# A decoder layer with attention and pooling heads: the pooling map multiplied into the output weight, and the order of VectorE's and ScalarE's work around it

## The chip, the cores and the metric

One core of a Trainium2 chip. The metric is the device time of one execution in microseconds, the median of several; lower is better.

## The reference, cut to what matters

The layer has 2048 tokens, width 1024, all in float32.

```python
hn = rmsnorm(h, g_attn_norm); z = hn @ w_in            # q 512, k 128, v 128, u 512 columns
a = sliding_window_sink_attention(rms(q), rms(k), v, sinks, rel_bias)   # 8 heads, window 128
# pooling heads: 4 groups of 128 channels, trailing mean over 2/4/8/16 tokens minus the token
outs.append((c - lag) / cnt - ug[:, :, g])
y = jnp.einsum('bsgc,gcd->bsgd', pooled, w_pool)
m = y.reshape(B, S, POOL_WIDTH) * pool_scale
h = h + jnp.concatenate([a, m], axis=-1) @ w_out
hn = rmsnorm(h, g_ffn_norm); h = h + (silu(hn @ w_gate) * (hn @ w_up)) @ w_down
h = h + sigmoid(rmsnorm(h, g_ple_norm) @ w_ple_gate) * (p @ w_ple_proj)
```

## The kernel before

Every product of two float32 matrices is made of three TensorE products of parts: a high part (a copy rounded to the matmul's type, made by ScalarE) and a low part (the rest, made by VectorE): high x high, high x low, low x high. Activations lie with features on the partitions, in four tiles of T = 512 tokens. One TensorE instruction makes 128 x 512 outputs, most accumulate in one of eight PSUM banks.

Each engine runs a program of its own, in an order written out by hand; semaphores join them. Weights come as panels of 128 x 1024. SP loads panel i once panel i-2 is split, ScalarE and VectorE make its parts (split), TensorE uses it. The sections are z0, z1, o0, z2, o1, z3, o2, o3: z_section(t) multiplies tile t by w_in in 20 halves, out_section(t) multiplies by w_out in 16 halves; a half is 12 products of 512 columns. The attention of tile s is hosted: its steps (scores, softmax, transposes of the probabilities in L2366, attend in L2388) are put behind halves of later sections by the table HOST, tile 0 in z1, tile 1 in o0 and z2, tile 2 in o1 and z3, tile 3 in o2. GpSimd makes the pooling sums, VectorE the mean (pool_mean), ScalarE and GpSimd its parts, and pool_y multiplies them by the map w_pool[g], by halves POOL_Z, POOL_O2 and POOL_O3; pool_y_hi and pool_y_rest scale the result and make its parts again. Beside the hosted step VectorE has row work in the same half: copy_u (pooling inputs from PSUM), qk_mean (sums of squares for the heads' norms), normalise2 (the FFN norm's scaling).

The table of the position bias is made at the start: a row of 383 per head (band) is written to DRAM 128 times (band_rows, spread_band) and read with a step one shorter than the row (load_bias), on GpSimd's queue.

After them come, twice (half = 0, 1), the FFN in 11 pairs of columns c by 7 products o (a two-by-two block scheme with 7 products for 8; ffn_beat(half, c, o)), the down projection, and the late rows: two ple_section(g), first the projection of p, then the gate. In the FFN's first pair the operands a0 to a6 (a_part_hi, a_rest, a_sums) and the weights' ring parts are still made, and in half 0 the last tile's norm (squares on ScalarE, add_squares on GpSimd, turn_squares and turn_rstd on TensorE). In the late rows norm3_hi and norm3_lo make the gate's input, copy_proj takes the projection out of PSUM, and square_late squares the second tile for its norm.

Of the kernel before, what the change touches and what calls it, by code (L numbers as in the profile page):

```python
# [29 lines left out]
BAND = 3 * P - 1  # L30
T = 512
# [79 lines left out]
def build(nc, x, p, w_in, w_out, g_attn, g_q, g_k, sinks, rel_bias, w_pool, pool_scale, g_ffn,  # L111
# [5 lines left out]
    scratch = nc.dram_tensor("band_rows", (NQ, P * BAND), F32, kind="Internal")  # L117
    h1_d = nc.dram_tensor("h1_T", (NT, P, KC, T), F32, kind="Internal")
    w_split = nc.dram_tensor("w_split", (SPLIT_END - KEPT_FROM, 2, P, PANEL), F32, kind="Internal")
    hnT_d = nc.dram_tensor("ffn_in_T", (NT, P, KC, T), F32, kind="Internal")  # L120
    hid_d = nc.dram_tensor("hidden_T", (2, 2, 2, FPAIRS, P, T), F32, kind="Internal")

    ctx = ExitStack()
    with ctx:
# [34 lines left out]
        kT_hi = sb("kT_hi", [P, (NB + 1) * P], RING0, F32R)  # L159
        wide_hi = sb("wide_hi", [P, KC, T], WIDE, F32R)  # L160
# [62 lines left out]
        sq_last = sb("sq_last", [P, 2, T], WIDE)  # L223
        acc_last = sb("acc_last", [P, T], WIDE + 4)
# [9 lines left out]
        def sb_small(name, shape):  # L234
# [61 lines left out]
        level, edged, pooled, pool_hi, pool_lo, y_done, y_hi, y_lo, u_carried = (  # L296
            sem("pool_level"), sem("pool_edge"), sem("pooled"), sem("pool_hi"), sem("pool_lo"),
            sem("pool_y"), sem("pool_y_hi"), sem("pool_y_lo"), sem("u_carried"))
# [71 lines left out]
        def pool_bank(s, g):  # L370
            return bank[(7 if g == 3 else 6) if s == NT - 1 else g % 2]
# [19 lines left out]
        def table(j):  # L391
            return bass.AP(scratch, j * PAIRS * P * BAND + P - 1,
                           [[BAND - 1, P], [P * BAND, PAIRS], [1, 2 * P]])

# [88 lines left out]
        def _(sp):  # L483
# [38 lines left out]
            def out_panel(c):  # L522
# [5 lines left out]
                return rows(w_out, 2 * r, 2 * r + 2, cols)  # L528
# [40 lines left out]
            def load_a(half, which):  # L569
# [13 lines left out]
                elif which == 2:  # L583
                    if half:
                        sp.wait_ge(panel_used, ple_at(1))
                    else:
                        sp.wait_ge(y_done, 16)
# [143 lines left out]
            for c in range(10):  # L731
# [297 lines left out]
        def _(act):  # L1029
# [345 lines left out]
            def ffn_section(half):  # L1375
                if half:
                    ring_part_hi(1, 1)
# [1357 lines left out]
```

## Time and profile before

| | |
|---|---|
| time, median of 3 | 2083.85 us (2082.37 to 2085.76) |
| the profiled execution | 2085.43 us; its span, first to last instruction, 2083.5 us |
| TensorE busy, mean granted clock | 2019.9 us, 97% of the span; 0.993 |
| VectorE, ScalarE, GpSimd busy | 1376.5 us (66%), 899.8 us (43%), 406.1 us (19%) |
| DMA | 293.27 MB, 141 GB/s over the span |

Busy time of TensorE counts overlapping records once. A clock of 1 is 2.4 GHz and 0.5 is 1.2 GHz. Releasers are inferred from semaphores; "issue" says that the profile shows no engine whose work ended the wait.

### The profile page before, as it was taken

Reading aid. Unit: us, or ns where it says so; the run is one execution under the profiler, and the core shown is the slowest. Engines: PE = TensorE matmul, PEld = TensorE weight load, DVE = VectorE, ACT = ScalarE, POOL = GpSimd, SP = SyncE. Lnnn points to the kernel's source line nnn. Section 1 sums busy time; section 2 is a strip of 40 time slices with the busy share of each in tenths; the row PEclk is TensorE's granted clock in tenths of the full one; section 3 lists DMA queues with packets and bytes.
Section 4 is the critical chain, followed back from the end, with each engine's and each line's share of the span. In section 5 each row is a group of like instructions: output and inputs, shape, how many; then the busy total and the mean of one; then the engine's idle time right before and its main releaser. Section 6 shows DMA issues by size and latency. Waiting matters only on the chain.

```text
span 2083.5 us, 26115 instructions
## 1 busy us (share of the span) xinstructions
PE 2019.9 (97%) x9546; PEld 1668.4 (80%) x9546; DVE 1376.5 (66%) x1920; ACT 899.8 (43%) x1460; POOL 406.1 (19%) x510
## 2 busy tenths in 40 slices
PE   8898999999999999999999999999999999999998
PEld 6687787877778888888888878788888888888787
DVE  4586574667687565565888755966556566987663
ACT  4385662747433333333333543533333333334542
POOL 4444545645230000000000220000000000001310
PEclk9999999999999999999999999999999999999999
DMA  7657556473943322324825128632232328352143
GB/s 191 188 178 232 202 189 228 156 257 102 348 132 112 106 71 68 109 66 157 315 60 167 29 58 217 166 107 71 75 102 66 97 84 291 126 165 68 41 131 101
DMA packets 197034, 293.27 MB, mean 141 GB/s; under 512 B 16299, under 2 KB 117588, under 8 KB 195628
## 3 DMA queue, kind: packets, MB, share of 16 engines
q1 hardware_dynamic: 171520, 211.92, 33.4%
q0 software_dynamic: 22976, 79.19, 11.1%
q8 instruction: 76, 1.25, 0.3%
q10 hardware_dynamic: 2412, 0.50, 0.1%
q14 instruction: 50, 0.41, 0.1%
HBM read 224.43 MB, written 68.69 MB: 141 GB/s over the span
## 4 chain that ended last, share of the span: by engine, by line
PE 84%; DVE 5%; DMA 4%; issue 3%; ACT 3%; POOL 1%; SPq 0%; ACTq 0%; DVEq 0%; POOLq 0%
PE bank L2584 13%; PE bank L2588 13%; PE bank L2586 13%; PE bank L2621 7%; PE bank L2622 7%; PE bank L2623 7%; PE bank L2284 4%; PE bank L2285 4%; PE bank L2286 4%; PE bank L2260 2%; PE bank L2261 2%; PE bank L2262 2%; DMA w_parts<-w_split 1%; PE bank L2353 1%; DMA raw<-in_w_ple_gate 1%
## 5 line engine op out<-in xcount | busy, mean ns | idle before, releaser
L2584 PE MATMUL bank<-a_hi,ring_hi 128*128 128x512 f32 x1232 | 481.3, 391 | 6.6 <-issue 5.4
L2586 PE MATMUL bank<-a_lo,ring_hi 128*128 128x512 f32 x1232 | 480.6, 390 | 0.0
L2588 PE MATMUL bank<-a_hi,ring_lo 128*128 128x512 f32 x1232 | 480.4, 390 | 0.0
L2584 PEld LDWEIGHTS bank<-a_hi,ring_hi 128*128 128x128 f32 x1232 | 231.6, 188 | 56.7 <-issue 6.6
L2586 PEld LDWEIGHTS bank<-a_lo,ring_hi 128*128 128x128 f32 x1232 | 231.7, 188 | 48.1
L2588 PEld LDWEIGHTS bank<-a_hi,ring_lo 128*128 128x128 f32 x1232 | 231.7, 188 | 48.1
L2621 PE MATMUL bank<-d_hi 128*128 128x512 f32 x616 | 240.1, 390 | 0.0
L2623 PE MATMUL bank<-d_hi,d_lo 128*128 128x512 f32 x616 | 240.0, 390 | 0.0
L2622 PE MATMUL bank<-d_lo,d_hi 128*128 128x512 f32 x616 | 239.9, 389 | 0.0
L1373 ACT ACTIVATE d_hi<-keep 128x1024 fp32r<-128x1024 f32 x132 | 139.8, 1061 | 201.9 <-PE bank L2623 184.9
L1997 DVE TENSOR_TENSOR d_lo<-keep,d_hi 128x1024 fp32r<-128x1024 f32 x132 | 164.1, 1245 | 52.9 <-ACT d_hi L1373 52.8
L970 POOL DMA_DIRECT2D hidden_T<-hid x88 | 47.6, 541 | 759.5 <-DVE hid L1946 739.9
L1288 ACT ACTIVATE ring_hi<-raws 128x1024 fp32r<-128x1024 f32 x80 | 84.7, 1058 | 224.6 <-PE bank L2588 211.9
L1910 DVE TENSOR_TENSOR ring_lo<-raws,ring_hi 128x1024 fp32r<-128x1024 f32 x80 | 97.7, 1222 | 100.6 <-ACT ring_hi L1288 100.6
L1547 DVE TENSOR_TENSOR w_lo<-raw,w_hi 128x1024 fp32r<-128x1024 f32 x68 | 86.8, 1276 | 111.7 <-ACT w_hi L1042 111.3
L2623 PEld LDWEIGHTS bank<-d_hi,d_lo 128*128 128x128 f32 x616 | 115.7, 188 | 24.2
L2621 PEld LDWEIGHTS bank<-d_hi 128*128 128x128 f32 x616 | 115.6, 188 | 24.0
L2622 PEld LDWEIGHTS bank<-d_lo,d_hi 128*128 128x128 f32 x616 | 115.7, 188 | 23.7
L817 POOL TENSOR_TENSOR acc<-acc,sq 128x512 f32<-128x512 f32 x66 | 101.9, 1544 | 114.3 <-ACT sq L1049 109.8
L1910 DVE TENSOR_TENSOR ring_lo<-t,ring_hi 128x1024 fp32r<-128x1024 f32 x63 | 79.4, 1260 | 66.9 <-ACT ring_hi L1288 66.9
L1042 ACT ACTIVATE w_hi<-raw 128x1024 fp32r<-128x1024 f32 x68 | 71.7, 1055 | 117.1 <-PE bank L2286 67.2
L1288 ACT ACTIVATE ring_hi<-t 128x1024 fp32r<-128x1024 f32 x63 | 66.5, 1056 | 115.1 <-DVE t L1896 115.1
(263 smaller groups left out, 3904.5 us busy)
## 6 DMA issues: line engine op xcount, KB each, us to landing
w_parts<-w_split POOLq DMA_DIRECT2D x88, 512.0 KB, 4.9
hidden_T<-hid POOLq DMA_DIRECT2D x88, 256.0 KB, 2.3
raws<-in_w_gate SPq DMA_DIRECT2D x80, 256.0 KB, 4.7
raws<-in_w_up SPq DMA_DIRECT2D x80, 256.0 KB, 5.0
keep<-hidden_T SPq DMA_DIRECT2D x66, 256.0 KB, 3.6
raw<-in_w_ple_gate SPq DMA_DIRECT2D x64, 256.0 KB, 4.2
keep<-in_w_down SPq DMA_DIRECT2D x44, 256.0 KB, 4.3
other<-hidden_T SPq DMA_DIRECT2D x44, 256.0 KB, 7.1
```

The lines of the kernel that those rows point to most:

```text
L817: nc.gpsimd.tensor_tensor(into[:, :], slots[:, 0, :] if j == 1 else into[:, :], slots[:, j % 2, :], ALU.add).then_inc(acc_done, 1)
L1288: nc.scalar.activation(ring_of(half, m)[0][:, :, :], ring_source(half, m), ACT.Copy).then_inc(ring_hi_done, 1)
L1373: nc.scalar.activation(d_hi[s % SLOTS][:, :, :], down_pair(s)[0], ACT.Copy).then_inc(d_hi_done, 1)
L1547: nc.vector.tensor_tensor(panel_lo(i), panel_raw(i), panel_hi(i).bitcast(F32), ALU.subtract).then_inc(lo_done, 1)
L1910: nc.vector.tensor_tensor(lo[:, :, :], ring_source(half, m), hi[:, :, :].bitcast(F32), ALU.subtract).then_inc(ring_lo_done, 1)
L1997: nc.vector.tensor_tensor(d_lo[s % SLOTS][:, :, :], down_pair(s)[0], d_hi[s % SLOTS][:, :, :].bitcast(F32), ALU.subtract).then_inc(d_lo_do ...
L2584: mm(dst[:, :], wh[:, g, cols], a_hi[o][:, k, :], start=fresh and k == 0, stop=False, skip_group_check=True)
L2586: mm(dst[:, :], wh[:, g, cols], a_lo[o][:, k, :], start=False, stop=False, skip_group_check=True)
L2588: ins = mm(dst[:, :], wl[:, g, cols], a_hi[o][:, k, :], start=False, stop=k == 3, skip_group_check=True)
L2621: mm(dst, wh[:, cols], ah, start=fresh and k == 0, stop=False, skip_group_check=True)
L2622: mm(dst, wh[:, cols], al, start=False, stop=False, skip_group_check=True)
L2623: ins = mm(dst, wl[:, cols], ah, start=False, stop=k == FPAIRS - 1, skip_group_check=True)
```

## The change

It multiplies the map into the weight: w_out's rows 512 to 1023 are scaled by pool_scale, and for each group multiplied from the left by w_pool[g] (whose transpose the host now passes). That is 24 products in z0 (mix_rows, behind halves 13 to 16), whose results ScalarE copies and GpSimd stores to DRAM (w_mixed); the panels of w_out's pooling rows are read from there. The pooled means' parts then go straight into the output product. The raw rows are loaded by four DMAs of 512 KB that ScalarE issues in half 7. ScalarE, VectorE and GpSimd wait for mixed_stored in half 1 of z1, SP ahead of the first output panel.

The band's rows are written 32 times (BAND_COPIES) in half 8 instead of 128 times in half 10, and the bias is read in eight DMAs on SP's queue, behind z0's panels.

VectorE: in hosted halves of the z sections rows_beside (normalise2, copy_u, qk_mean) now stands behind the hosted step, half 19 excepted; the panel split stands ahead of the norm_lo of z1's half 0; the block-0 qk_normalise moves from half 8 to half 3 of o0 and o1. The first FFN pair has an order of its own, first_beat; the squares of the last tile come before it (four in half 13 of o3, four at its start), in the buffers sq and acc. In the late rows of each half split(ple+2) and copy_proj come between the norm3_hi, ahead of square_late; VectorE's split(ple+2) likewise. In front of the first chunk's norm_hi in o0 and o1 ScalarE waits for the z panels of the next tile; waits on y_lo become waits on pool_lo.

The diff, cut to its core:

```diff
+BAND_COPIES = 32
+BIAS_LOADS = 2 * (P // BAND_COPIES)
...
-POOL_Z, POOL_Z_COPY = {14: (0,), 16: (1,), 17: (2,), 18: (3,)}, {15: (0,), 17: (1,), 18: (2,), 19: (3,)}
-POOL_O2, POOL_O2_COPY = {9: (0,), 13: (1,), 15: (2,)}, {9: (0,), 13: (1,), 15: (2,)}
-POOL_O3, POOL_O3_COPY = {0: (3,)}, {0: (3,)}
+POOLED_HI_AT, POOLED_LO_AT = {10: 0, 11: 1, 12: 2, 13: 3}, {11: 0, 12: 1, 13: 2, 14: 3}
+POOLED_AT, POOLED_COPY_AT = {13: 0, 14: 1, 15: 2, 16: 3}, {14: 0, 15: 1, 16: 2, 17: 3}
+POOLED_STORE_AT = {16: (0, 1), 17: (2,), 18: (3,)}
...
+        def mixed_bank_of(g, e):
+            return bank[((4, 6), (7, 5))[g % 2][e]]
...
+                    if c == 0:
+                        sp.wait_ge(mixed_stored, 16 * NPOOL)
                     load(OUT_AT[t] + c, out_panel(c))
...
-                return rows(w_out, 2 * r, 2 * r + 2, cols)
+                return rows(w_mixed[:, :], 2 * r - 4, 2 * r - 2, cols)
...
+            def load_bias():
+                sp.wait_ge(band_stored, 32)
+                for at in range(0, P, BAND_COPIES):
+                    for j in range(2):
+                        sp.dma_start(bias[at:at + BAND_COPIES, :, j, :], table(j, at)).then_inc(bias_landed, 16)
...
+            load_bias()
             for t in range(NT - 1):
                 for c in range(10):
                     load_z(t + 1, c)
...
+                    if t == 0 and half == 8:
+                        spread_band()
...
-                    if t == 0 and half == 10:
-                        spread_band()
-                    if t == 0 and half == 13:
-                        load_bias()
...
+            def store_mixed(g):
+                pool.wait_ge(mixed_copied, 2 * g + 2)
+                pool.dma_start(w_mixed[g * P:(g + 1) * P, :], mixed[g][:, :]).then_inc(mixed_stored, 16)
...
-            def pool_y_hi(s, g):
...
+            def pooled_rows_hi(g):
+                if g == 0:
+                    act.wait_ge(consts, CONSTS + 16 * NPOOL)
+                nc.scalar.activation(wo_hi[g][:, :], wo_raw[g][:, :], ACT.Copy,
+                                     scale=scale_sb[:, g:g + 1]).then_inc(wp_hi_done, 1)
+
+            def copy_mixed(g):
+                for e in range(2):
+                    act.wait_ge(mixed_bank, 2 * g + e + 1)
+                    nc.scalar.activation(mixed[g][:, e * T:(e + 1) * T], mixed_bank_of(g, e)[:, :],
+                                         ACT.Copy).then_inc(mixed_copied, 1)
...
+                        for g in range(NPOOL):
+                            act.dma_start(wo_raw[g][:, :], w_out[QW + g * P:QW + (g + 1) * P, :]).then_inc(consts, 16)
...
                     for b in COPY_Q_AT[t > 0].get(half, ()):
                         copy_q(t, b)
+                    if t == 0 and half in POOLED_HI_AT:
+                        pooled_rows_hi(POOLED_HI_AT[half])
                     if half == SPREAD1_AT + 1:
                         copy_spread1(t)
+                    if t == 0 and half in POOLED_COPY_AT:
+                        copy_mixed(POOLED_COPY_AT[half])
...
+                        if k == 0:
+                            act.wait_ge(panel_used, Z_AT[t + 1] + 10)
...
                         if half == 13:
                             ring_part_hi(0, 0)
+                            for k in range(4):
+                                act.wait_ge(out_added, 24 + k + 1)
+                                square(NORM2[3], k, h_last[:, k, :], sq)
...
-                for b in range(NB):
-                    norm3_hi(g, b)
+                norm3_hi(g, 0)
+                norm3_hi(g, 1)
+                split(ple + 2)
+                norm3_hi(g, 2)
+                for b in range(3):
+                    copy_proj(g, 0, b)
+                norm3_hi(g, 3)
+                copy_proj(g, 0, 3)
...
-            def pool_y_rest(s, g):
-                dve.wait_ge(y_hi, 4 * s + g + 1)
...
+            def pooled_rows_lo(g):
+                dve.wait_ge(wp_hi_done, g + 2)
+                nc.vector.scalar_tensor_tensor(out=wo_lo[g][:, :], in0=wo_raw[g][:, :],
...
+            def rows_beside(t, half):
+                if t >= 2 and half in SCALE2_AT:
+                    normalise2(t - 2, SCALE2_AT[half])
+                for g in U_COPY_AT[t > 0].get(half, ()):
+                    copy_u(t, g)
+                if half in QK_MEAN_AT.get(t, {}):
+                    qk_mean(t, QK_MEAN_AT[t][half])
...
+                    if half == 19 or not late:
+                        rows_beside(t, half)
...
                     hosted("z", t, half, Z_AT[t] + half // 2 + 1 if half % 2 == 0 and late else None)
+                    if half < 19 and late:
+                        rows_beside(t, half)
...
+            def first_beat(half, o):
+                q = FPAIRS * half
+                n = OPS * q
+                if o == 0:
+                    t_sum(half, 0, 0)
+                    t_sum(half, 0, 1)
+                    ring_part_lo(half, 2)
+                    if half == 0:
+                        a_rest(0, 3)
+                if o == 1:
+                    ring_part_lo(half, 3)
+                    t_sum(half, 0, 2)
+                    t_sum(half, 0, 3)
+                if o == 2:
+                    ring_part_lo(half, 4)
+                    a_rest(half, 4)
+                    if half == 0:
+                        sum_squares(NORM2[3], bank[6])
+                    a_sums(half, 3)
+                if o == 3:
+                    a_sums(half, 4)
+                    a_rest(half, 5)
+                    ring_part_lo(half, 5)
+                if o == 4:
+                    sum_with(q, 0, bank[1], bank[4], n + 1)
+                    a_rest(half, 6)
+                    ring_part_lo(half, 6)
...
+                    if half == 0:
+                        dve.wait_ge(acc_done, 7 * NORM2[3] + 7)
+                    hidden(4 * q, cg[:, :], cu[:, :])
+                if o == 5:
+                    sum_with(q, 1, bank[2], bank[5], n + 3)
+                    ring_part_lo(half, 7)
...
+                    hidden(4 * q + 1, cg[:, :], cu[:, :])
+                if o == 6:
+                    dve.wait_ge(product, 2 * (n + 5) + 2)
+                    hidden(4 * q + 2, bank[0][:, :], bank[3][:, :])
+                    ring_part_lo(half, 8)
...
-                        if half == 8:
+                        if half == 3:
                             qk_normalise(t + 1, 0)
...
-            def pool_y(s, g):
...
+            def mix_rows(g):
+                pe.wait_ge(wp_lo_done, g + 2)
+                if g == 0:
+                    pe.wait_ge(kvcopied, NB)
+                elif g >= 2:
+                    pe.wait_ge(mixed_copied, 2 * g - 2)
+                for e in range(2):
+                    dst, cols = mixed_bank_of(g, e), slice(e * T, (e + 1) * T)
+                    mm(dst[:, :], wp_hi[:, g, :], wo_hi[g][:, cols], start=True, stop=False)
+                    mm(dst[:, :], wp_hi[:, g, :], wo_lo[g][:, cols], start=False, stop=False)
+                    mm(dst[:, :], wp_lo[:, g, :], wo_hi[g][:, cols], start=False, stop=True
+                       ).then_inc(mixed_bank, 1)
...
                         turn_squares(NORM1[0], acc, bank[7])
                     if t == 0 and half == 17:
-                        pe.wait_ge(kvcopied, 2)
+                        pe.wait_ge(mixed_copied, 2 * NPOOL)
                         turn_squares(NORM1[1], acc, bank[5])
+                    if t == 0 and half in POOLED_AT:
+                        mix_rows(POOLED_AT[half])
...
-                            if b < 2:
-                                pe.wait_ge(y_lo, 4 * t + 3 + b)
...
                     if e == 0 and r >= 2 and part == 0:
-                        pe.wait_ge(y_lo, 4 * t + 2 * r - 2)
+                        pe.wait_ge(pool_lo, 4 * t + 2 * r - 2)
...
-                            if half == 0 and c == 0 and (o, g) == (4, 0):
-                                turn_squares(NORM2[3], acc_last, bank[6])
-                            if half == 0 and c == 0 and (o, g) == (6, 1):
+                            if half == 0 and c == 0 and (o, g) == (1, 1):
+                                turn_squares(NORM2[3], acc, bank[6])
+                            if half == 0 and c == 0 and (o, g) == (4, 1):
                                 turn_rstd(NORM2[3], bank[7])

```

## Rows read from the trace of the kernel before

**Rows 1.** the page, busy time of an engine: us, share of the span, instructions.
```profile
PE 2019.9 (97%) x9546; PEld 1668.4 (80%) x9546; DVE 1376.5 (66%) x1920; ACT 899.8 (43%) x1460; POOL 406.1 (19%) x510
```

**Rows 2.** TensorE's waits: whom it waited for, us in total, times, longest.
```profile
PE bank L2260 <- DVE w_lo L1547: 12.0, 2, 10.2
PE bank L2284 <- ACT proj_first L1405: 10.3, 2, 5.2
PE bank L2301 <- DVE w_lo L1547: 6.4, 1, 6.4
PE bank L2584 <- issue: 5.4, 3, 2.3
PE bank L2366 <- issue: 4.8, 5, 1.9
PE bank L2388 <- issue: 4.2, 3, 1.6
PE bank L2284 <- DVE mix_lo L1765: 3.0, 2, 1.8
PE bank L2327 <- DVE qkn L1624: 2.4, 1, 2.4
```

**Rows 3.** windows: stretch, length, each engine's busy us (instructions), TensorE's clock, DMA share, GB/s.
```profile
68.10:73.10 5.00, 5.00 (x12) 3.94 (x13) 0.58 (x1) 0.00 (x0) 4.82 (x4) 0.50 0.41 107
203.40:206.40 3.00, 3.00 (x10) 2.42 (x9) 2.40 (x6) 1.08 (x3) 0.34 (x1) 0.52 0.97 281
594.60:599.00 4.40, 4.40 (x12) 3.42 (x13) 4.40 (x2) 0.00 (x0) 3.12 (x2) 0.61 0.00 0
1224.20:1230.40 6.20, 6.16 (x15) 4.85 (x16) 2.20 (x2) 5.19 (x9) 1.37 (x2) 0.51 0.19 42
...
650.00:700.00 50.00, 50.00 (x222) 41.44 (x221) 31.02 (x35) 17.53 (x24) 2.70 (x6) 1.00 0.35 104
30.00:45.00 15.00, 15.00 (x105) 13.98 (x105) 7.02 (x12) 7.51 (x12) 8.05 (x7) 1.00 0.81 212
140.00:170.00 30.00, 26.90 (x157) 21.76 (x156) 25.45 (x60) 21.50 (x53) 18.19 (x20) 1.00 0.42 130
```

**Rows 4.** timeline of TensorE around one pool_y: start us, us, instruction.
```profile
158.65 0.48 PE L2445 MATMUL bank<-mix_hi,wp_hi 128*128 128x512 f32 x1
...
159.43 0.40 PE L2301 MATMUL bank<-wide_hi,w_hi 128*128 128x512 f32 x1
```

**Rows 5.** timelines of ScalarE, GpSimd, TensorE before panel 9, and DMA issues.
```profile
62.62 1.06 ACT L1042 ACTIVATE w_hi<-raw 128x1024 fp32r<-128x1024 f32 x1 [6.84 <-DMA raw<-in_w_in]
...
61.59 1.57 POOL L1007 DMA_DIRECT2D bias<-band_rows  x2 [4.45 <-DMA band_rows<-band]
...
68.10 0.77 PE L2301 MATMUL bank<-wide_hi,w_hi 128*128 128x512 f32 x1 [6.36 <-DVE w_lo L1547]
...
band_rows<-band POOLq DMA_DIRECT2D x1, 1532.0 KB, 14.1
```

**Rows 6.** timeline of VectorE in z1, halves 16 and 17, before a softmax step.
```profile
160.35 0.69 DVE L1589 TENSOR_TENSOR u<-bank,spread 128x512 f32<-128x512 f32 x1
160.96 0.81 DVE L1607 TENSOR_REDUCE qss<-qk_sq 128x10 f32<-128x640 f32 x1
161.69 0.74 DVE L1765 SCALAR_TENSOR_TENSOR mix_lo<-bank,scale_sb,mix_hi 128x512 fp32r<-128x512 f32 x1
```

**Rows 7.** timelines of VectorE and GpSimd in the first FFN beat.
```profile
591.11 3.38 DVE L1874 TENSOR_TENSOR a_lo<-a_raw,a_hi 128x2048 fp32r<-128x2048 f32 x1
...
607.53 2.29 DVE L1874 TENSOR_TENSOR a_lo<-a_raw,a_hi 128x2048 fp32r<-128x2048 f32 x1 [0.79 <-ACT a_hi L1265]
...
589.25 8.61 POOL L817 TENSOR_TENSOR acc_last<-acc_last,sq_last 128x512 f32<-128x512 f32 x4 [5.31 <-ACT sq_last L1049]
```

**Rows 8.** timelines of GpSimd and ScalarE at the start of the late rows.
```profile
1219.51 6.20 POOL L817 TENSOR_TENSOR acc<-acc,sq 128x512 f32<-128x512 f32 x4 [10.34 <-ACT sq L1049]
...
1223.52 2.04 ACT L1405 ACTIVATE proj_first<-bank 128x512 f32<-128x512 f32 x4
```

More of the change, by code:

```diff
@@ L295, in build @@
             sem("attn_hi"), sem("attn_lo"))
-        level, edged, pooled, pool_hi, pool_lo, y_done, y_hi, y_lo, u_carried = (
+        level, edged, pooled, pool_hi, pool_lo, u_carried = (
             sem("pool_level"), sem("pool_edge"), sem("pooled"), sem("pool_hi"), sem("pool_lo"),
-            sem("pool_y"), sem("pool_y_hi"), sem("pool_y_lo"), sem("u_carried"))
+            sem("u_carried"))
+        mixed_bank, mixed_copied, mixed_stored = (
+            sem("pool_out_banks"), sem("pool_out_copied"), sem("pool_out_stored"))
         outp, out_added, h1_stored, h_landed = (
@@ L1220, in out_section @@
                         split(OUT_AT[t] + half // 2 + 1)
-                    for g in {2: POOL_O2_COPY, 3: POOL_O3_COPY}.get(t, {}).get(half, ()):
-                        pool_y_hi(3, g)
                     if t < 2 and half in CHUNK_AT:
@@ L1326, in ffn_beat @@
                     ring_part_hi(half, m)
+                if c == 0 and o == 3:
+                    a_part_hi(half, 6)
                 if o == 0 and c:
@@ L1377, in ffn_section @@
                     ring_part_hi(1, 1)
+                else:
+                    for k in range(4, KC):
+                        act.wait_ge(out_added, 24 + k + 1)
+                        square(NORM2[3], k, h_last[:, k, :], sq)
                 for c in range(FPAIRS):
@@ L1380, in ffn_section @@
                         ffn_beat(half, c, o)
-                        if c == 0 and half == 0 and o < 4:
-                            if o == 0:
-                                act.wait_ge(panel_used, ROW_PANELS)
-                            for k in (2 * o, 2 * o + 1):
-                                act.wait_ge(out_added, 24 + k + 1)
-                                square(NORM2[3], k, h_last[:, k, :], sq_last)
                         if c == FPAIRS - 1 and o >= 5:
@@ L1456, in ple_section @@
                     split(ple + 1)
-                split(ple + 2)
-                if not second:
+                    split(ple + 2)
+                    for b in range(NB):
+                        copy_proj(g, 0, b)
+                else:
                     for j in range(4, KC):
                         square_late(g + 1, j)
-                for b in range(NB):
-                    copy_proj(g, 0, b)
                 for e in range(2):
@@ L1808, in z_section @@
                         norm_lo(11, x1[:, 3, :])
+                    if half in Z_SPLIT_AT[t > 0] and not late and (t or half < 19):
+                        split(Z_AT[t] + Z_SPLIT_AT[t > 0][half])
                     if t == 1 and half == 0:
@@ L1811, in z_section @@
                             norm_lo(8 + k, x1[:, k, :])
-                    if half in Z_SPLIT_AT[t > 0] and not late and (t or half < 19):
-                        split(Z_AT[t] + Z_SPLIT_AT[t > 0][half])
                     if t == 0 and half == 6:
@@ L2128, in ple_section @@
                     split(ple + 1)
-                    split(ple + 2)
-                else:
                     split(ple + 2)
@@ L2507, in z_section @@
                         turn_rstd(NORM1[t], bank[3])
-                    if t:
-                        for g in POOL_Z.get(half, ()):
-                            pool_y(t - 1, g)
             def out_section(t):
@@ L2535, in out_section @@
                               behind_first=put_off("o", t, half), before=free)
-                    for g in {2: POOL_O2, 3: POOL_O3}.get(t, {}).get(half, ()):
-                        pool_y(3, g)
                     if t < 2 and half == SUM1_AT:
```

130 lines of the change are left out of this document (46 added, 84 removed).

## The prediction, made before the result was known

> **What bounds the kernel now.** I read the page first. TensorE is busy for 2019.9 us, 97% of the span of 2083.5 [rows 1], so the time is TensorE's work plus 63.6 us in which it stands, plus what the work loses at the lower clock. Second, the view of TensorE's waits, which says where those 63.6 us lie and who ended each wait; [rows 2] has its large rows. Third, windows of single stretches: in the steady stretch 222 matrix products of 512 columns fill 50 us, 0.225 us each, which is the price of one here (the 390 ns of a record overlap). Behind the long waits the granted clock falls to 0.5 (1.2 instead of 2.4 GHz): 12 products take 5.0 us behind the wait of 6.4, 15 take 6.2 us behind that of 5.2 [rows 2, 3]. So a wait that goes gives back its length and the slow stretch behind it. Last, the timeline of each engine before each wait, for what stood in front of the instruction that TensorE needed.
>
> **The change, part by part.** The profiled execution took 2085.4 us (span 2083.5); the median of the plain runs is 1.6 us under it. I sum against the profiled one and take 1.6 off at the end.
>
> *The pooling map's products go.* pool_y ran 16 times, three products each; one takes 0.78 us from its first product to the next foreign one [rows 4], 16 x 0.78 = 12.5 us of TensorE. The copies pool_y_hi and pool_y_rest go with them (the latter 0.74 us each on VectorE, [rows 6]). What comes is mix_rows, 24 products of 512 columns: 24 x 0.225, and some 0.09 at each of four changes of operand, 5.8 us, all in the first z section, halves 13 to 16.
>
> *They land in front of the 6.4 us wait.* Half 17 waits for panel 9. ScalarE got it from DMA at 62.6 after 6.8 us of idleness [rows 5], while the table of band rows was being written, 1532 KB, 14.1 us to landing [rows 5]; VectorE's share of panel 9 then stood behind a reduction that waited for GpSimd, which sat 4.45 us before the bias loads from the same table [rows 5]. The change writes a quarter of the table (32 copies instead of 128), earlier, and moves the bias loads to SP's queue. TensorE went on at 68.1 [rows 5]; it now comes to panel 9 at 68.1 - 6.4 + 5.8 = 67.5, so the wait would be nearly gone without any faster DMA, and the slow stretch of 5.0 us with 12 products gives back 5.0 - 12 x 0.225 = 2.3 us. Net: -6.4 - 2.3 + 5.8 = -2.9. The other work (four ScalarE scalings of 1.06 us as its w_hi [rows 5], eight copies of 0.5 as the proj copies [rows 8], four VectorE steps of 2 x 0.74) lies on engines with room: ScalarE and VectorE were busy 7.5 and 7.0 of 15 us [rows 3]; without that cover it would be 14 us, in front of the panels' splits. On SP's queue the eight bias loads stand behind panel 9 and ahead of panels 10 and 11, whose need is over 10 us later; on GpSimd's the stores stand ahead of powers_qk, needed at half 19. Unmeasured is the extra traffic: 2.1 MB of raw rows on ScalarE's queue at 31 us, when DMA already moved 212 GB/s with a share of 0.81 [rows 3]. Bounds: 0 if it fits into gaps, 2.1 MB / 212 GB/s = 9.9 us of delay to panels 6 and 7 if it goes first, less some 5 us that those are early (each is asked for two panels ahead, 2 x 24 x 0.225 = 10.8 us, of which landing and splitting use about half). I take 1 us. The new waits on mixed_stored, on three engines and on SP's queue at half 1 of z1, cost nothing while the last of four stores, begun near 69, lands before 67.5 + 48 x 0.225 = 78.3; later, each us holds up the attention's first step. ScalarE's new waits (panel_used at the first chunk, acc_T before the u3 copy) and the pool_lo waits in place of y_lo name work that is long done by my walk: 0.
>
> The Trainium skill ("DMA: Bandwidth & Descriptors", Issuing engines are not separate DMA queues) says that DMAs of all issuing engines run on the same 16 engines and interleave. That speaks against the loads from ScalarE's queue; by it the sum would have some 5 us here where I take 1. It is a rival below.
>
> *The split ahead of norm_lo.* In z1, half 0, VectorE made four norm_lo and then the panel's low part, for which TensorE waited 12.0 - 10.2 = 1.8 us [rows 2]. The panel's part now comes first: -1.8. The four have until half 4.
>
> *qk_normalise at half 3 of the output section.* TensorE waited 2.4 us for qkn [rows 2], and the clock fell after: 10 products and transposes in 3.0 us [rows 3], 1.4 too many. The inputs are ready since z1. Both go: -3.8.
>
> *The hosted attention step first.* Before the longest of attend's three waits (1.6 us, near 164), VectorE did copy_u 0.69, qk_mean 0.81 and pool_y_rest 0.74 ahead of the softmax step [rows 6]: 2.2 us ahead of a chain that TensorE waits for. Of this kind are the three waits of attend (4.2 us), those on the pooled low part (3.0, as pool_y_rest is gone), and 0.7 of the 4.8 us before the transposes of the probabilities [rows 2]; the rest of the 4.8 has add_out, pool_mean or slow copies in front, which stay. Sum 7.9. But VectorE is busy 25.5 of 30 us in 140 to 170 [rows 3] and its deferred work must fit behind, so I take 80%: -6.3. For the same reason not all of the 12.5 us arrives: where TensorE comes sooner to a step of VectorE and ScalarE it waits. I give back a quarter, +3.1. Bounds: 0 and all 12.5. GpSimd's squares_qk waits for the later qk_mean, and behind it on its queue stand the sink's return and the part loads; these are needed several halves later.
>
> *The first FFN beat.* TensorE waited 5.4 us there with "issue" as releaser [rows 2] (4.4 in half 0, 1.0 in half 1), and slow matmuls follow: 12 in 4.4 us, 1.7 too many [rows 3]. In front of it VectorE does a_rest in 3.38 us, while an undisturbed one takes 2.29 [rows 7], beside GpSimd's four additions of 8.61 us [rows 7]. The change puts the a_rest and ring parts ahead of sum_with and hidden, and squares and additions before the beat. I walk the new order: ring part 5 is ready near 598, TensorE wants it at 598; a_rest(6) ends near 602, the cg sum near 604.5, wanted at 604. So half 0 keeps about 1 us: -(4.4 + 1.7) + 1 = -5.1, and half 1 -1.0.
>
> The Trainium skill ("GPSIMD Engine Reference", 8. Key points) says that GpSimd shares SBUF interfaces with VectorE and contends with VectorE instructions of two SBUF inputs. By it the moved additions now slow the low part and two t_sums at 571 to 578 instead, some 3 x 1.1 us; that is the 1 us I keep, and without it the sum would be -6.1. The trace agrees: 3.38 against 2.29 us [rows 7].
>
> *The start of the late rows.* Twice TensorE waits for proj copies, 10.3 us in all [rows 2], each with a slow stretch, 15 products in 6.2 us, 2.8 too many [rows 3]: 2 x (5.15 + 2.8) = 15.9. The copies stood on ScalarE behind four squares paced by GpSimd's additions (6.20 us from 1219.5; the copies start at 1223.5, [rows 8]). They now come before the squares, which start some 0.8 us later. What is late next: TensorE finishes the first gate panel at 1224.2 - 5.2 + 24 x 0.225 = 1224.4; the additions end at 1219.5 + 0.8 + 6.2 = 1226.5, turn_squares waits for them, and the next panel's split stands behind the fourth square. So 2.4 us of wait return (1226.5 + 0.35 for the transposes against 1224.4), and 0.5 at turn_rstd, whose sum and powers now follow a late split. Gain 2 x (7.95 - 2.9) = -10.1. Whether so short a wait lowers the clock is open; behind the one of 2.4 in [rows 2] it fell: up to 1.5 us each, and I take none of it.
>
> Sum: -12.5 - 2.9 + 1.0 - 1.8 - 3.8 - 6.3 + 3.1 - 5.1 - 1.0 - 10.1 = -39.4. Profiled 2085.4 - 39.4 = 2046.0; less 1.6, 2044.4.
>
> **Rivals.**
> *The raw rows crowd the first panels.* For: DMA share 0.81 there. Against: the band rows' 1532 KB shrink to 383 and leave soon after. Panels late by 9.9 - 5 = 5 us, and with the clock's 2.3 behind it: 7 instead of 1, 2050.
> *VectorE takes the attention waits back.* For: 25.5 of 30 us busy. Against: it had 4.5 us left even there, and loses 16 x 0.74 us of pool_y_rest. Then neither the 6.3 nor another half of the 12.5 arrives: 2044.4 + 6.3 + 6.2 = 2057.
> *The late rows' wait only moves.* The squares and the split behind them cost as much as the copies did: 2044.4 + 10.1 = 2054.5.
> *More comes than I counted.* Nothing is given back (3.1), all 7.9 arrive, no us is lost to the panels: 2044.4 - 3.1 - 1.6 - 1.0 = 2039; with no return of the late wait (5.8) 2033.
> *Slower.* The row work deferred behind the hosted step makes a round trip in every hosted half 12 to 19 of three z sections: qk_mean, GpSimd's squares, the sink's return and the exponentials wait for each other. It costs 24 halves times the trip; from 39.4 / 24 = 1.6 us on it eats all, and a trip of 3 us gives 2044 + 72 = 2116. For: the queues do cross so. Against: the sink's return is wanted only four steps later.
> *No change:* every reordered wait stays, as something else ends it at the same time, and only the products count, with the start 5 us late: 12.5 - 5.8 - 5 = 1.7, 2082.
>
> **Numbers.** Forecast 2044.4, chance 0.48; first rival 0.11; VectorE 0.13; late rows 0.08; more 0.14; slower 0.03; none 0.03. Range 2032 to 2059, which takes in all but the last two and some of the spill. A change under 0.2% (4.2 us) a measurement of this kernel cannot tell from none. Faster 0.95, same 0.02, slower 0.03.
>
> **What would show it.** TensorE's products fall by 24. No wait and no low clock near 62 to 73 and 203; none of L1765's line; waits of attend under 1 us in sum; in the late rows a wait of 2 to 3 us before turn_squares in place of 5.2 before the gate; at most 1 us in the first beat. I am wrong if TensorE waits near 45 to 55 us for panel 6 or 7, or if the waits of attend and of the transposes grow together with VectorE's use.

## The result, and the profile after

The change brings 2067.24 us (median of 4, 2064.23 to 2069.11) against 2083.17 us for the kernel before: ratio 0.992, 95% interval 0.9903 to 0.9938, or 15.9 us. The profiled execution gained 19.9 us of span, 2083.5 to 2063.6. I had said 2044.4, with 2032 to 2059 as the range. Faster was right; the size was not.

The page of the changed kernel, busy time of an engine [rows 1]:

```profile
PE 2008.2 (97%) x9522; PEld 1662.2 (81%) x9522; DVE 1372.2 (66%) x1908; ACT 899.2 (44%) x1456; POOL 412.6 (20%) x512
```

TensorE's busy time fell by 11.7 us and its products by 24. So the time in which it stands fell only from 63.6 to 2063.6 - 2008.2 = 55.4 us, where some 30 us of waits were to go. TensorE's waits in the changed kernel, in the columns of [rows 2]:

```profile
PE bank L2332 <- DVE w_lo L1583: 11.6, 2, 10.4
PE bank L2356 <- DMA w_parts<-w_split: 9.0, 2, 6.9
PE bank L2356 <- issue: 6.0, 1, 6.0
PE bank L2458 <- issue: 4.7, 3, 2.3
PE bank L2438 <- issue: 4.1, 4, 1.9
PE bank L2458 <- DVE probsT_lo L1706: 3.6, 3, 2.3
PE bank L2384 <- POOL acc L832: 3.5, 3, 1.6
PE bank L2332 <- DMA w_parts<-w_split: 1.8, 1, 1.8
...
PE bank L2642 <- DVE cg L1968: 0.4, 1, 0.4
```

The waits that were to go are gone: 6.4 us for panel 9, 10.3 for the copies of the projection, 2.4 for qkn, 3.0 for mix_lo, and of the 5.4 in the first FFN beat 0.4 is left. Two new ones of 6.9 and 6.0 us stand before L2356, the output product, near 311 and 450, and the transposes of the squares wait for GpSimd's acc (3.5). A third thing is worse: attend (L2458) waits 4.7 + 3.6 = 8.3 us; in the kernel before it was 5.1 with all releasers, of which [rows 2] has 4.2.

To see where the time went I paired the products of the two traces by their order, and took how far the changed kernel is ahead of the one before (negative) at each of them. The table gives how much was won in each stretch; stretches are in times of the kernel before, and the give-back of 3.1 is put into 210 to 590.

| stretch | predicted | changed | mean first | ScalarE's loads | both |
|---|---|---|---|---|---|
| 0 to 75, first z section | -1.9 | -1.4 | -3.0 | -2.0 | -1.0 |
| 75 to 210 | -12.0 | -9.6 | -12.1 | -7.7 | -11.7 |
| 210 to 590, rest of the attention | -9.3 | **+12.8** | +4.1 | -3.2 | -5.4 |
| 590 to 1200, first FFN half | -5.1 | -7.2 | -7.4 | -7.2 | -7.2 |
| 1200 to 1240, late rows | -5.1 | -4.2 | -5.8 | -6.1 | -4.5 |
| 1240 to 1370 | -1.0 | -4.8 | -4.4 | -4.2 | -3.9 |
| to the end, late rows again | -5.1 | -5.5 | -3.9 | -5.5 | -3.8 |
| sum | -39.4 | -20.0 | -32.5 | -35.9 | -37.6 |

(The last three columns are experiments told below. Of the 7.2 us in the row from 590, 0.5 is no gain: four transposes moved across its start. Kernels that are the same in a stretch still differ there by up to 3 us, in 0 to 75 above all.) Outside of one stretch the prediction had 30.1 us, and 32.8 came. In 210 to 590, 22 us are missing, and 14.8 of them in two steps: the changed kernel's lead falls from 13.9 to 6.3 us between 317 and 320 of the kernel before, and from 3.5 us ahead to 3.6 behind between 447 and 450. GpSimd's timeline around the first, in the changed kernel (start, duration, instruction):

```profile
293.94 1.25 POOL L850 TENSOR_TENSOR qk_sq<-qkv 128x640 f32<-128x640 f32 x1 [6.85 <-DVE qss L1643]
295.28 0.38 POOL L872 TENSOR_SCALAR qms<-qss 128x10 f32<-128x10 f32 x1
295.74 1.98 POOL L877 TENSOR_TENSOR qrs<-qms,minus_half 128x10 f32<-128x10 f32 x1
297.70 1.25 POOL L850 TENSOR_TENSOR qk_sq<-qkv 128x640 f32<-128x640 f32 x1
...
301.23 1.19 POOL L866 DMA_DIRECT2D w_parts<-w_split  x2
```

and the same place in the kernel before:

```profile
302.18 1.25 POOL L835 TENSOR_TENSOR qk_sq<-qkv 128x640 f32<-128x640 f32 x1 [4.95 <-DVE qss L1607]
...
309.36 1.19 POOL L851 DMA_DIRECT2D w_parts<-w_split  x2
```

GpSimd sits 6.85 us for qss, VectorE's reduction (qk_mean), then runs squares and powers, and only behind them issues the two DMAs that bring panel 39's parts. The load is issued 8.1 us earlier than in the kernel before, but TensorE is 11 to 14 us earlier. Beside it run SP's loads, and TensorE stands until 310.77; SP's and TensorE's timelines in the changed kernel:

```profile
296.33 1.76 SPq L562 DMA_DIRECT2D stage<-in_x  x4
298.19 1.96 SPq L579 DMA_DIRECT2D h<-in_x  x4
...
310.77 0.77 PE L2356 MATMUL bank<-mix_hi,w_parts 128*128 128x512 f32 x1 [6.87 <-DMA w_parts<-w_split]
```

At 450 it is panel 56. In the kernel before its load was issued at 437.6, before SP's four loads of h (from 438.0); now it comes behind them:

```profile
438.71 2.22 SPq L579 DMA_DIRECT2D h<-in_x  x4
...
440.14 1.19 POOL L866 DMA_DIRECT2D w_parts<-w_split  x2
...
450.21 0.77 PE L2356 MATMUL bank<-mix_hi,w_parts 128*128 128x512 f32 x1 [6.00 <-issue]
```

A third place shows what the moved reduction does to VectorE itself. VectorE's, GpSimd's and TensorE's timelines in the changed kernel, second z section:

```profile
165.02 1.26 POOL L850 TENSOR_TENSOR qk_sq<-qkv 128x640 f32<-128x640 f32 x1
166.31 0.82 DVE L1643 TENSOR_REDUCE qss<-qk_sq 128x10 f32<-128x640 f32 x1 [1.23 <-POOL qk_sq L850]
167.04 0.68 DVE L1706 TENSOR_TENSOR probsT_lo<-bank,probsT_hi 128x512 fp32r<-128x512 f32 x1
...
167.78 0.38 PE L2458 MATMUL bank<-probsT_hi,vv 128*128 128x256 f32 x1 [2.31 <-DVE probsT_lo L1706]
```

The reduction, now last in its half, stands 1.23 us for GpSimd's squares, and the next step's probsT_lo, for which TensorE waits, stands behind it.

Behind the two long waits the clock falls. Windows, columns as in [rows 3]:

```profile
311.00:316.00 5.00, 5.00 (x16) 3.99 (x17) 0.00 (x0) 0.00 (x0) 0.54 (x2) 0.69 1.08 371
450.30:455.30 5.00, 5.00 (x18) 3.78 (x20) 0.00 (x0) 0.00 (x0) 0.00 (x0) 0.63 1.10 412
```

16 products in 5 us are 5.0 - 16 x 0.225 = 1.4 us too slow, 18 are 1.0.

### The profile page after: what moved, and what is told of

Its sections match the earlier page's. It is cut to its first block, busy times and chain, and to the rows that moved or that the text cites. A ratio compares the mean times of both kernels' runs of the same rounds, so it can differ in the third digit from the quotient of the medians.

```text
span 2063.6 us, 26048 instructions
## 1 busy us (share of the span) xinstructions
PE 2008.2 (97%) x9522; PEld 1662.2 (81%) x9522; DVE 1372.2 (66%) x1908; ACT 899.2 (44%) x1456; POOL 412.6 (20%) x512
## 4 chain that ended last, share of the span: by engine, by line
PE 83%; DVE 5%; DMA 4%; issue 3%; ACT 3%; POOL 2%; SPq 0%; ACTq 0%; POOLq 0%; DVEq 0%
PE bank L2642 13%; PE bank L2646 13%; PE bank L2644 13%; PE bank L2680 7%; PE bank L2679 7%; PE bank L2681 7%; PE bank L2356 5%; PE bank L2357 5%; PE bank L2358 5%; DMA w_parts<-w_split 1%; DMA raw<-in_w_in 1%; PE bank L2332 1%; PE bank L2334 1%; PE bank L2333 1%; PE bank L2425 1%
## 5 line engine op out<-in xcount | busy, mean ns | idle before, releaser
L832 POOL TENSOR_TENSOR acc<-acc,sq 128x512 f32<-128x512 f32 x72 | 113.0, 1569 | 117.9 <-ACT sq L1066 112.6
```

Source lines behind the costliest of these rows:

```text
L832: nc.gpsimd.tensor_tensor(into[:, :], slots[:, 0, :] if j == 1 else into[:, :], slots[:, j % 2, :], ALU.add).then_inc(acc_done, 1)
```

## The experiments

Theory A: the reductions, put behind the hosted step, hold up GpSimd's queue, and the part loads stand in it. Theory B: the loads are slow because of the traffic beside them, whatever the order. Theory C: VectorE, fuller now, takes the attention's waits back. Each time is a median, with the ratio to runs of the kernel before on the same chip; those had medians of 2081.4 to 2083.5 us on the several chips, so a difference of two times below is good to some 2 us where their chips differ, and the ratios decide.

| kernel | us | ratio, 95% |
|---|---|---|
| the change | 2067.2 | 0.9920 (0.9903 to 0.9938) |
| qk_mean ahead of the hosted step | 2052.9 | 0.9853 (0.9835 to 0.9870) |
| all row work ahead | 2054.8 | 0.9860 (0.9842 to 0.9877) |
| h loaded behind the parts | 2065.2 | 0.9908 (0.9892 to 0.9924) |
| part loads on ScalarE | 2049.6 | 0.9841 (0.9819 to 0.9863) |
| both: qk_mean ahead, loads on ScalarE | 2045.9 | 0.9824 (0.9803 to 0.9845) |
| all row work ahead, loads on ScalarE | 2045.8 | 0.9813 (0.9799 to 0.9827) |
| 128 copies of the band's rows | 2076.4 | 0.9976 (0.9958 to 0.9993) |
| before + row work behind the hosted step | 2100.5 | 1.0086 (1.0064 to 1.0108) |
| before + part loads on ScalarE | 2082.9 | 0.9994 (0.9984 to 1.0005) |
| before + the late rows' order | 2074.2 | 0.9957 (0.9945 to 0.9970) |

**qk_mean alone ahead of the hosted step.**

```diff
+                    if half in QK_MEAN_AT.get(t, {}):
+                        qk_mean(t, QK_MEAN_AT[t][half])
                     if half == 19 or not late:
                         rows_beside(t, half)
```

> The changed kernel, with qk_mean alone back ahead of the hosted step in the z sections; copy_u and normalise2 stay behind it. In the changed kernel TensorE waits 6.9 us near 304 and 6.0 us near 444 for w_parts, loads that GpSimd issues behind its chain of squares and powers for the heads' norms, and that chain starts when VectorE's reduction is done. Theory A (the deferred reductions hold up GpSimd's queue, and so the part loads): the reduction comes about 2.8 us earlier against TensorE, the first wait shrinks to about 4 us, and the second to 0 to 3 us because its load is then issued ahead of the four loads of h again; 5 to 10 us faster than the changed kernel, some 2057 to 2062. Theory B (the part loads are slow because SP's loads of h and x run beside them, whatever the order on GpSimd): both waits stay within 1 us, within 2 us of the changed kernel's time. Theory C (VectorE takes the attention's waits back): the waits of attend grow by 1 us each, slower by 1 to 3 us.

This one instruction, back in its place, gives 14.3 us (14.0 by the ratios). In the profiles the difference is 12.5, of which 11.2 lie between 75 and 590 us; 1.6 lie in the first z section, where the two kernels are the same. GpSimd's timeline:

```profile
287.84 1.25 POOL L850 TENSOR_TENSOR qk_sq<-qkv 128x640 f32<-128x640 f32 x1 [4.94 <-DVE qss L1643]
...
295.71 1.18 POOL L866 DMA_DIRECT2D w_parts<-w_split  x2
```

The load is issued 5.5 us earlier than in the changed kernel, but it still stands behind SP's loads of h (from 294.84) and takes 11.3 us to its use in place of 9.5; TensorE comes 2.6 us earlier too, and so still waits 5.71 us for panel 39, 1.2 less than before the repair. The wait of 6.0 for panel 56, now issued ahead of the loads of h, is gone with its slow stretch, 7.1 us. And the waits of attend fell from 8.3 to 6.1 us, the one of 2.31 near 168 among them. So theory A holds for panel 56 and hardly for 39, and theory C, as a wait of VectorE for GpSimd, for some 2 us, but it was the moved qk_mean that caused it.

**All the row work ahead of the hosted step**, as the kernel before has it.

```diff
-                    if half == 19 or not late:
-                        rows_beside(t, half)
+                    rows_beside(t, half)
...
-                    if half < 19 and late:
-                        rows_beside(t, half)
```

> The changed kernel with normalise2, copy_u and qk_mean all back ahead of the hosted step, as in the kernel before; so the reordering of the z sections alone is undone. Theory A (deferred rows hold up GpSimd's queue and SP's loads): faster than the changed kernel by 5 to 12 us, as both part loads and h loads are issued earlier against TensorE. Theory B (contention of transfers alone): within 2 us. The prediction's own account (hosted step first brings 6 us): slower by 4 to 6 us, with attend's waits back at 1 to 1.6 us each.

12.5 us faster than the change, not slower as my own account wanted. Panel 39 still costs a wait of 4.5 us. Undoing the reordering of the z sections is a gain.

**The loads of h behind the parts.**

```diff
+                        sp.wait_ge(parts_landed[parts_slot(39)], 128)
                         for b in range(NB):
                             load_h(1, b)
...
                     if t == 2 and c >= 9:
+                        sp.wait_ge(parts_landed[parts_slot(57)], 320)
                         load_h(2, 0)
```

> The changed kernel; SP waits until the parts of panels 39 and 57 have landed before it issues the loads of h of tiles 1 and 2. So the order on GpSimd stays, and only the traffic beside the two late loads goes. Theory B (contention makes the two loads take 9.5 and 10 us in place of about 5): the waits of 6.9 and 6.0 us fall to about 2.5 and 1.5, and 8 to 11 us are gained, unless add_out then waits for h. Theory A (issued late): as the loads are still issued late, the waits fall little, at most 2 us in all.

(The second late panel is 56; 57 is loaded just behind it.) TensorE's timeline, the two panels 39 and 40:

```profile
307.01 0.77 PE L2358 MATMUL bank<-mix_hi,w_parts 128*128 128x512 f32 x1 [2.70 <-DMA w_parts<-w_split]
...
319.30 0.77 PE L2358 MATMUL bank<-mix_hi,w_parts 128*128 128x512 f32 x1 [5.03 <-DMA w_parts<-w_split]
```

The load of panel 39 was issued at 301.66 and used at 307.01, 5.4 us; behind the loads of h it took from 301.23 to 310.77, 9.5 us. So traffic is the other half: theory B is right that it nearly doubles the load. But the traffic hits the next load: TensorE waits 5.03 us for panel 40 instead, and 2 us are won in all, less than the intervals can tell. The wait of 6.0 for panel 56 fell to 1.2. The 8 to 11 us of theory B did not come, as the traffic only moved. Both theories hold, and go together: a late issue also lands the load among others.

The Trainium skill ("DMA: Bandwidth & Descriptors", Issuing engines are not separate DMA queues) has DMAs of all issuers interleave on the same 16 engines; 5.4 against 9.5 us agrees.

**The part loads issued by ScalarE**, at the start of the same halves; VectorE's order stays as changed.

```diff
-                    pool.dma_start(w_parts[parts_slot(i)][:, part, :], w_split[kept, part]
+                    act.dma_start(w_parts[parts_slot(i)][:, part, :].bitcast(F32), w_split[kept, part]
                                    ).then_inc(parts_landed[parts_slot(i)], 16)
```

> The changed kernel with the loads of w_parts issued by ScalarE in place of GpSimd, at the start of the same halves; the order of VectorE's work stays as changed. Moving the reductions ahead gave 14 us already, but left a wait of 5.7 us for panel 39, whose load ran beside four loads of h. Theory A (the loads are late because they stand in GpSimd's queue): panels 39 and 56 are asked for when TensorE frees their slot, both waits (6.9 and 6.0 us) fall under 1 us and their slow stretches go; 12 to 18 us faster than the changed kernel, 2049 to 2055. Theory B (traffic): the loads come sooner but take as long beside h; the wait for panel 39 stays at 2 to 4 us, 2055 to 2060. Rival: ScalarE stands before the freed slot ahead of its exponentials, and the waits before the transposes of the probabilities grow by as much; no gain.

17.7 us faster than the change (16.5 by the ratios). TensorE's waits:

```profile
PE bank L2458 <- issue: 4.7, 3, 2.3
PE bank L2438 <- issue: 3.7, 3, 1.8
PE bank L2332 <- DMA w_parts<-w_split: 3.6, 1, 3.6
PE bank L2384 <- POOL acc L832: 2.6, 2, 1.3
PE bank L2458 <- DVE probsT_lo L1706: 2.6, 2, 2.3
PE bank L2356 <- DMA w_parts<-w_split: 2.0, 2, 1.4
```

No wait over 1.4 us is left for an output panel, with VectorE's and GpSimd's other work untouched and SP's program as it was. ScalarE's and SP's timelines, the load of panel 39 and the loads of h:

```profile
299.98 0.81 ACTq L1189 DMA_DIRECT2D w_parts<-w_split  x2
...
303.75 2.10 SPq L579 DMA_DIRECT2D h<-in_x  x4
```

TensorE is here 5.2 us later than in the changed kernel. Counted from TensorE the loads of h stand where they stood, and the load of panel 39 is issued 6.5 us sooner, now ahead of them; it landed 5.3 us after its issue. So what cost the time was where the part loads stood, which made them late and put them behind the traffic; this run does not part the two. Panel 40, issued at 303.7 beside h, took some 10 us to land and no wait came of it: here traffic cost only the loads that had no slack. ScalarE's issues go through another kind of DMA queue (hardware_dynamic on the page, GpSimd's software_dynamic); the median time to landing of the 88 part loads is 4.6 us there and 4.7 in the changed kernel, so a faster queue is not likely what was won, and in the kernel before the same move wins nothing (below).

ScalarE's own waits are not quite free. The transposes (L2438) do not wait longer, but TensorE's wait for the second stored panel (L2332) grew from 1.8 us at 224 to 3.6 at 227, as ScalarE issued it later.

**Both, and both with all row work ahead.**

> The changed kernel with both: qk_mean ahead of the hosted step, and the loads of w_parts issued by ScalarE. If the two repair the same cause (a late load), together they give what the better of them gives plus the wait of 5.7 us for panel 39 and its slow stretch of 2 us that the first left: 2044 to 2048. If ScalarE's waits cost the attention steps something, 2050 to 2053. If VectorE's order has a worth of its own, it is the difference to the kernel with ScalarE's loads alone.

> The changed kernel with all the row work (normalise2, copy_u, qk_mean) ahead of the hosted step as before, and the loads of w_parts issued by ScalarE. With the loads off GpSimd's queue this shows what VectorE's new order is worth by itself. The prediction's account (hosted step first is worth some 6 us, mostly before attend): 4 to 6 us slower than the 2045.9 of the kernel that puts qk_mean alone ahead, near 2051. If only the place of qk_mean matters: within 2 us of 2046 to 2048. If the old order was the better one throughout: 2042 to 2044.

2045.9 and 2045.8: the two repairs are of one cause and together give 3.7 us more than the better one. In the first of these kernels TensorE is at panel 39 within 1 us of where it was in the changed kernel (12.9 us ahead of the kernel before, against 13.9) and does not wait for it at all, so the wait is not gone merely because TensorE comes later. With the loads off GpSimd, the old order of VectorE is in sum no worse than the new one. The attend waits in the second kernel:

```profile
PE bank L2455 <- issue: 5.9, 4, 2.4
...
PE bank L2455 <- DVE probsT_lo L1706: 0.6, 2, 0.3
```

6.5 us, against 6.1 in the first and 7.3 with all row work behind. Putting normalise2 and copy_u behind the hosted step is worth nothing that I can measure (0.9824 and 0.9813, on two chips, with intervals that overlap); putting qk_mean there costs 3.7 us even with the loads off GpSimd. Either kernel beats both originals.

**The hosted step ahead of the row work, in the kernel before.**

> The kernel before with one edit: normalise2, copy_u and qk_mean stand behind the hosted step in halves below 19 of the z sections (pool_y_rest stays ahead). The prediction's account, VectorE's part alone: a few of the attend waits go, 2 to 4 us faster. Theory A (the deferred reductions delay GpSimd's part loads): panels 39 and 56 were 0.7 and 0.3 us late already in the kernel before, so each us of delay counts: 3 to 10 us slower, with a wait for w_parts near 318 and 448.

19 us slower, more than either account. But only part is theory A. TensorE's waits:

```profile
PE bank L2451 <- DVE u L1589: 10.9, 4, 3.6
...
PE bank L2290 <- DVE mix_lo L1765: 6.3, 3, 3.1
...
PE bank L2290 <- issue: 3.4, 1, 3.4
```

10.9 us are pool_y (here L2451) waiting for copy_u, which takes the pooling inputs out of PSUM, and 3.3 more are mix_lo. The changed kernel has neither product. The 3.4 at 464, for panel 56, is the wait of theory A. For panel 39, where theory A wanted a wait too, there is none over 1.0: TensorE itself came 9 us late. So this run confirms the sign of the order edit, and its size says little about the change.

**The part loads on ScalarE, in the kernel before.**

> The kernel before with one edit: the loads of w_parts issued by ScalarE instead of GpSimd. If the late loads were already the hidden limit of the kernel before (it reached panels 39 and 56 only 0.7 and 0.3 us ahead of them), they cost it just the small waits seen there, 1.8 + 1.8 us and 0.3: 1 to 4 us faster, 2078 to 2081. If ScalarE's new waits hold up the attention: 2 to 5 us slower. If the gain is 10 us or more, the loads held the kernel back in a way that its waits do not show.

No difference in time. Its waits changed places: those before the output product (1.8 us, and 0.3 at panel 56) are gone, and the one for the second stored panel grew from 1.8 us to 4.1. As long as TensorE came no sooner, the place of the loads cost nothing in sum: a limit just under the surface.

**128 copies of the band's rows.**

```diff
-BAND_COPIES = 32
+BAND_COPIES = 128
```

> The changed kernel with 128 copies of the band's rows in place of 32 (1532 KB, written in half 8) and two bias loads in place of eight. My step in the prediction: the products of the map take the time in which panel 9 was late, so the copies matter little: at most 1 to 2 us slower and no wait over 2 us before half 17. Rival: the table's traffic is what makes panel 9 late; then a wait of 3 to 6 us stands before panel 9 or ahead of it (panels 7, 8), with a slow stretch behind it, 4 to 8 us slower. Or the first attention step waits for the bias.

9.1 us slower than the change (11.7 by the ratios); the rival was right, and its 4 to 8 us were too few. TensorE's timeline in the first z section:

```profile
60.12 0.77 PE L2373 MATMUL bank<-wide_hi,w_hi 128*128 128x512 f32 x1 [3.92 <-DVE w_lo L1583]
```

The transfers, issue to landing, between 20 and 60 us in this kernel, and then in the changed one (KB each, us):

```profile
raw<-in_w_in SPq DMA_DIRECT2D x10, 256.0 KB, 9.1
...
band_rows<-band POOLq DMA_DIRECT2D x1, 1532.0 KB, 17.6
```

```profile
raw<-in_w_in SPq DMA_DIRECT2D x12, 256.0 KB, 6.1
...
band_rows<-band POOLq DMA_DIRECT2D x1, 383.0 KB, 9.6
```

A panel takes 9.1 instead of 6.1 us while the larger table is written. By 75 us this kernel is 5.0 us behind the changed one; the rest comes at 320 (1.1) and in smaller steps, and its runs spread over 11 us.

**The late rows' order alone, in the kernel before.**

> The kernel before with the late rows' order alone: split of the first gate panel and copy_proj between the parts of the normalised rows, ahead of the squares, in both halves. The prediction gave this 10.1 us: the waits of 5.2 us for the copies go with their slow stretches of 2.8, and 2.9 of waits come back at the transposes of the squares and of the norm. The changed kernel's profile showed it as about 4.2 + 5.5 us. Expected by that: 8 to 11 us faster, 2071 to 2074, with waits of about 1.8 and 0.7 twice. Rival (the wait only moves): within 3 us of the kernel before.

Ratio 0.9957, 9.0 us of 2083.5, as expected. TensorE's waits for the copies are gone; before the transposes (L2317) stands

```profile
PE bank L2317 <- POOL acc L817: 2.7, 2, 1.3
```

## Why the prediction was wrong, point by point

**The step that failed** is the last sentence on the hosted step: "GpSimd's squares_qk waits for the later qk_mean, and behind it on its queue stand the sink's return and the part loads; these are needed several halves later." I had the queue right and did not look at the slack. It could be read from the kernel before: panel 39's load was issued at 309.36, and TensorE waited 0.7 us for it at 318.49. A load that arrives 0.7 us late already has no slack at all, and my sum let TensorE come to it some 17 us sooner. Measured: 14.8 us in two waits with their slow stretches, and 17.7 won by taking the loads off the queue. The two are not alike. Panel 56 was late by the moved qk_mean (its wait is gone once that goes back), panel 39 mostly because TensorE came sooner to a load behind the traffic of h: it waits 5.7 us with qk_mean back and 4.5 with all row work back, and that kernel is still 10 us above my forecast.

**The hosted step first, -6.3.** Worth about 0 by itself, and a loss of 14 us with qk_mean in it. The waits of attend did not go, they grew (5.1 us before, 8.3 after, 6.1 to 6.5 repaired). That pool_y, 0.78 us each, no longer stands in front of attend, so that TensorE reaches it sooner, fits the numbers; I did not test it apart. The rival "VectorE takes the attention waits back" had this part right, but its 2057 came without the two long waits. The trip of the "slower" rival (the reduction waits for GpSimd) is the 1.23 us above; of VectorE's 16 reductions four waited so (1.2 to 3.3 us), not one in each of 24 halves.

**The pooling map, -12.5.** Busy time fell by 11.7: 12.5 - 5.8 = 6.7 for the products, and the rest is slow stretches that went, less the new ones. In the repaired kernel ("both") 75 to 590 brought 17.1 us where 21.3 were predicted, 4.2 less. That stretch holds the 6.3 for the hosted step as well as the give-back of a quarter (3.1), and no run parts the two.

**The first z section, -1.9.** -1.4 measured, and -1.0 to -3.8 in six kernels that do not differ there; waits of 1.0 to 1.5 us for a panel near 43 to 49 in three of these seven profiles, none in the others, are about the 1 us for the raw rows. The sum took off the whole 6.4 us although by its own walk (TensorE at 67.5, the panel at 68.1) 0.6 would stay. But the reason I gave, that the wait for panel 9 "would be nearly gone without any faster DMA", was wrong: with the large table 5 us of it return, earlier. And the last store of the mixed weight landed later than my 78.3: GpSimd issued it only at 79.17, behind squares and powers, the same oversight as with the part loads. It landed at 85.7, and VectorE waited for it until 86.09:

```profile
86.09 0.29 DVE L1683 TENSOR_TENSOR kT_lo<-bank,kT_hi 128x128 fp32r<-128x128 f32 x1 [0.43 <-DMA w_pool_out<-mixed]
```

It cost TensorE 0.5 us before the first logits.

**The split ahead of norm_lo, -1.8; qk_normalise, -3.8.** 75 to 90 brought 1.5, with that 0.5 in it; 176 to 210 brought 4.2. The waits went as walked, but the 4.2 does not prove the 3.8: two kernels without the edit of qk_normalise (the late rows' order alone, and the row work behind the hosted step in the kernel before) have 0.9 and 0.8 us for qkn in place of 2.4, and won 2.3 and 2.7 us in the same stretch. The profile before was an unlucky one there.

**The first FFN beat, -5.1 and -1.0.** 7.2 is in the row of half 0, 0.5 of it by the moved transposes: of the 1 us that I kept, 0.4 of waits stayed. The moved additions slowed VectorE as foreseen (two t_sums took 2.31 and 2.13 us, against 1.22 and 1.23 in the kernel before), and TensorE did not wait for it. In half 1, 4.8 came in 1240 to 1370. Of these 1.5 to 2.9 are no gain of this edit: the three kernels made from the kernel before, which do not have it, won 1.5, 2.7 and 2.9 there. In the profile before stand waits near 1305 to 1317 (1.1 in all) that these three hardly have.

**The late rows, -10.1.** 4.2 + 5.5 = 9.7 in the changed kernel, 9.0 alone. The return was as walked: wait for the additions, then for the norm. GpSimd's additions and TensorE's transposes in the changed kernel:

```profile
1216.43 4.14 POOL L832 TENSOR_TENSOR acc<-acc,sq 128x512 f32<-128x512 f32 x3 [0.45 <-POOL acc L832]
...
1220.71 0.63 PE L2384 MATMUL bank<-ident,acc 128*128 128x128 f32 x4 [1.61 <-POOL acc L832]
```

1.6 where I had 2.4, and a short slow stretch behind.

**Luck.** The repaired kernels reach 2045.9 us, close to my 2044.4, but not by my sum: 4.2 us too little between 75 and 590 are made up by the first beat and by the 3.9 at 1240 to 1370, where I had 1.0 and where most came to kernels without the edit too.

## What to carry to other kernels

Before work is taken out of the bounding engine, list the loads that it meets by their slack, issue to landing to first use, and not by their waits: the one that is 0.7 us late today can take back what is won ahead of it (here 7.7 of 13.9 us). An engine that issues DMAs should not have them behind arithmetic that waits for a third engine; here ScalarE could issue them for 1.8 us more of waits at one panel, and the order of VectorE then mattered little (3.7 us for qk_mean, nothing measurable for the rest). A reordering "within one half" must be followed through each queue that waits for the moved instruction.

## What the runs showed that I had not expected

Two DMAs of 512 KB took 5.4 us from issue to use with 1 MB of other loads issued in the 5 us before, and 9.5 us with 3 MB. A table of 383 KB in place of 1532 changed the median landing time of the weight loads beside it from 9.1 to 6.1 us. And one kind of instruction, 0.81 us long, moved within its half on an engine that is busy 66% of the time, was worth 14 us.
